# Decoder layer: the PLE embeddings parked in memory during the expert rounds, and y_a's half of the output product placed first

## The edit

- After the eighth part of the output product the first 6 MB of expert weights are issued (before: after the fourteenth). For that all eight parts of y_a come first, then the eight of y_b; banks and waits follow.
- The embeddings are stored to memory once they are complete. Their place takes the down matrices of experts 6 and 7, and they are loaded back behind the rows of the experts' results. The first three refills and three pairs of rounds are written out of their loops.
- ScalarE, and no longer VectorE, scales the rows for the gather. ScalarE issues their stores too.
- The square root of the last two tiles makes one of its three Newton turns ahead of the masks and two behind them. The small steps of the routing weights go behind the index lists, and their last part behind the rounds. ScalarE evicts the embeddings after it has scaled the last rows.
- Small scratch tensors lie elsewhere in SBUF, and logits alternate between two banks.

```diff
+    pw_dram = nc.dram_tensor("pw_rows", [P, NT * D], F32, kind="Internal").ap()
...
+        extra = work[:, 0:4096].rearrange("p (s b) -> p s b", s=2)
...
+        OUT_BANKS = ((2, 5, 0, 1, 2, 3, 0, 1), (2, 3, 0, 1, 2, 3, 0, 1))
...
+            def refill(pair, q, e, downs=True):
...
+                if not downs:
+                    return
                 sp.wait_ge(block_done, end)
...
-            def store_rows(t):
-                sp.wait_ge(xs_ready, t + 1)
-                sp.dma_start(hn_dram[t * P:t * P + P], xs[:, t % 2]).then_inc(st_hn[t % 2], 16)
-
-            for t in range(NT - 1):
-                store_rows(t)
-
-            sp.wait_ge(wo_done, 4 * NT - 2)
+            sp.wait_ge(wo_done, 2 * NT)
             load_gate(0)
...
             sp.wait_ge(ld_xg[0], 16)
             sp.wait_ge(pw_done, 2 * NT)
             load_up(5)
+            sp.wait_ge(pw_ready, 2 * NT)
+            sp.dma_start(pw_dram, work[:, 0:4096]).then_inc(st_pw, 16)
+            sp.wait_ge(ld_down[0], 64)
+            sp.wait_ge(st_pw, 16)
+            for c in range(2):
+                sp.dma_start(extra[:, :, c * D:c * D + D], down_v[6:8, :, c].rearrange("a p d -> p a d"))\
+                    .then_inc(ld_down[0], 16)
             sp.wait_ge(idx_ready, 1)
-            with sp.Fori(0, 4) as i:
+            refill(0, 0, 6, False)
+            refill(1, 1, 8)
+            refill(2, 2, 10)
+            with sp.Fori(1, 4) as i:
                 for pair in range(3):
                     refill(pair, 3 * i + pair, 6 * i + (6 + 2 * pair))
...
+            sp.dma_start(work[:, 0:4096], pw_dram).then_inc(ld_pw, 16)
...
                 last.then_inc(pp_done, 1)
 
-            pe.wait_ge(yblo_ready, 4)
-            output_part(0, 1, (4, 5))
-            squares_of_y_b()
-            output_part(0, 1, (6, 7))
-            output_part(1, 1, (4, 5, 6, 7))
-            transposes_of_p(0)
-            for t in range(1, NT - 1):
+            for n in range(2, 2 * NT):
+                if n >= 4:
+                    pe.wait_ge(ha_ready, (1, 1, 3, 4)[n - 4])
+                if n == 5:
+                    pe.wait_ge(yblo_ready, 4)
+                output_part(n, 0, (0, 1, 2, 3))
+                if n == 3:
+                    squares_of_y_b()
+                if n in (3, 5):
+                    transposes_of_p((n - 3) // 2)
+            transposes_of_p(2)
+            transposes_of_p(3)
+            for t in range(NT):
                 n = 2 * t
-                pe.wait_ge(yalo_ready, t + 1)
-                pe.wait_ge(h_ready, n - 1)
-                output_part(n, 0, (0, 1, 2, 3))
-                turned_h(t - 1)
+                pe.wait_ge(*((ha_ready, 5) if t == 0 else (ha_ready, 7) if t == 1 else (h_ready, n - 3)))
                 output_part(n, 1, (4, 5, 6, 7))
-                logits(t - 1)
...
-            output_part(n, 1, (4, 5, 6, 7))
-            output_part(n + 1, 1, (4, 5))
-            turned_h(NT - 1, (0,))
-            output_part(n + 1, 1, (6, 7))
+                if t:
+                    turned_h(t - 1)
+                pe.wait_ge(*((ha_ready, 6) if t == 0 else (ha_ready, 8) if t == 1 else (h_ready, n - 2)))
+                output_part(n + 1, 1, (4, 5))
+                if t == NT - 1:
+                    turned_h(t, (0,))
+                output_part(n + 1, 1, (6, 7))
+                if t:
+                    logits(t - 1)
             turned_h(NT - 1, (1,))
-            transposes_of_p(NT - 1)
             logits(NT - 1)
...
             with pe.Fori(0, first_rounds) as k:
                 expert_round(k, 0, 1)
-            with pe.Fori(0, NPAIR // 3) as i:
+            pair_rounds(1, 1, 1)
+            pair_rounds(2, 2, 1)
+            pair_rounds(3, 0, 2, [extra[:, s] for s in range(2)])
+            with pe.Fori(1, NPAIR // 3) as i:
                 for s in range(3):
                     pair_rounds(3 * i + s + 1, (s + 1) % 3, i + 1 + (s == 2))
...
+            def scaled_rows(t):
...
+                act_e.wait_ge(rsh_ready, t // 2 + 1)
+                if t >= 2:
+                    act_e.wait_ge(st_hn[t % 2], 16)
+                e_.activation(xs[:, t % 2].rearrange("p (k a) -> p a k", k=KD), h[:, t].rearrange("p (a k) -> p a k", k=KD),
+                              ACT.Copy, scale=rs[:, 1, t:t + 1]).then_inc(xs_ready, 1)
+                act_e.wait_ge(xs_ready, t + 1)
+                act_e.dma_start(hn_dram[t * P:t * P + P], xs[:, t % 2]).then_inc(st_hn[t % 2], 16)
+
+            for t in range(NT):
+                turned_p(t)
             for t in range(NT - 1):
                 if t:
                     upper_h(t - 1)
                 act_e.wait_ge(h_ready, 2 * (t + 1))
                 squares_of_h(t, slice(0, D), ss3[:, 1, t:t + 1], t + 1)
-                turned_p(t)
+                if t == 1:
+                    scaled_rows(0)
+                    scaled_rows(1)
...
+            scaled_rows(2)
+            scaled_rows(3)
 
             def embedded(n):
                 act_e.wait_ge(pw_done, n + 1)
                 e_.activation(pW[:, n // 2, n % 2 * 512:n % 2 * 512 + 512], ps[n % 4][:, :], ACT.Copy)\
                     .then_inc(pw_ready, 1)
 
-            embedded(0)
-            embedded(1)
+            for n in range(2 * NT):
+                embedded(n)
...
+            def rsqrt(dst, m, n, width, begin=True, turns=3):
...
-            def update(n, w, count):
+            def update(n, w):
...
+                dve.wait_ge(wo_done, 2 * NT * w + n + 1)
+                if w:
+                    dve.wait_ge(ha_ready, n + 1)
...
-            link(update(0, 0, 3))
-            link(update(1, 0, 3))
+            for n in range(4):
+                update(n, 0)
             dve.wait_ge(sb_done, 1)
             v.tensor_copy(ssab[:, 1], ps[6][:, 0:NT]).then_inc(sb_read, 1)
             dve.wait_ge(sb_read, 1)
             rsqrt(rsab[:, 1], ssab[:, 1], DA, NT)
+            for n in range(4, 2 * NT):
+                update(n, 0)
...
-            for t in range(NT - 1):
+            for t in range(NT):
                 n = 2 * t
...
+                update(n, 1)
                 if t:
                     lower_h(t - 1)
-                update(n, 1, 2 * n + 2 if t else 3).then_inc(h_ready, 1)
+                update(n + 1, 1)
                 if t:
                     raw_logits(t - 1)
...
+                if t == 1:
+                    dve.wait_ge(sq_done[1], 2)
+                    rsqrt(rs[:, 1, 0:2], ss3[:, 1, 0:2], D, 2)
+                    dve.sem_inc(rsh_ready, 1)
+                if t == 2:
+                    link(masks(0, 2))
             dve.wait_ge(sq_done[1], NT + 1)
             link(v.tensor_tensor(ss3[:, 1, NT - 1:NT], ssh[:, 0:1], ssh[:, 1:2], ALU.add))
-            rsqrt(rs[:, 1, NT - 1:NT], ss3[:, 1, NT - 1:NT], D, 1)
-            dve.sem_inc(rsh_ready, 1)
+            rsqrt(rs[:, 1, 2:4], ss3[:, 1, 2:4], D, 2, turns=1)
             raw_logits(NT - 1)
             masks(2, NT).then_inc(mb_ready, 1)
-
-            link(v.tensor_tensor(lgg[:, :, :], lgg[:, :, :], top_g[:, :].unsqueeze(2).broadcast_to([P, NT, NG]),
-                                 ALU.subtract))
-            v.tensor_tensor(lgg[:, :, :], lgg[:, :, :], rs[:, 1].unsqueeze(2).broadcast_to([P, NT, NG]), ALU.mult)\
-                .then_inc(ex_in, 1)
+            rsqrt(rs[:, 1, 2:4], ss3[:, 1, 2:4], D, 2, begin=False, turns=2)
+            dve.sem_inc(rsh_ready, 1)
             dve.wait_ge(pp_done, NT)
...
             dve.sem_inc(xgc_ready, 1)
+            dve.wait_ge(ex_out, 2)
...
+                    if n == 0:
+                        dve.wait_ge(ld_pw, 16)
```

More of the change, by code:

```diff
@@ L176, in hybrid_layer @@
         rrec = sb("rrec", [P, H * NT])
-        scratch = [work[:, 4096:7168], work[:, 8192:8960]]
-        used = [0, 0]
+        scratch = [work[:, 4096:6144], work[:, 3072:4096], work[:, 8192:8944]]
+        room = [2048, 1024 - 2 * NT * NCOL, 752]
+        used = [0, 0, 0]
         def tmp(*shape, dt=F32):
@@ L184, in tmp @@
                 n *= d
-            part = 0 if used[0] + n <= 3072 - 2 * NT * NCOL else 1
+            part = min(i for i in range(3) if used[i] + n <= room[i])
             at = used[part]
             used[part] += n
-            assert used[1] <= 752
             v = scratch[part][:, at:at + n]
@@ L193, in tmp @@
             return v.rearrange(f"p ({' '.join(names)}) -> p {' '.join(names)}", **dict(zip(names, shape)))
-        ohs_at, ohb_at = mem_at + 4 * (36864 + 4096), mem_at + 4 * (36864 + 7168 - 2 * NT * NCOL)
+        ohs_at, ohb_at = mem_at + 4 * (36864 + 4096), mem_at + 4 * (36864 + 4096 - 2 * NT * NCOL)
         used[0] = 1024
@@ L256, in hybrid_layer @@
         ld_wpg = [sem(f"ld_wpg{b}") for b in range(2)]
+        st_pw = sem("st_pw")
+        ld_pw = sem("ld_pw")
         ld_xg = [sem(f"ld_xg{b}") for b in range(2)]
@@ L265, in hybrid_layer @@
         xs_ready = sem("xs_ready")
-        xs3_ready = sem("xs3_ready")
         rsh_ready = sem("rsh_ready")
@@ L315, in hybrid_layer @@
```

(91 more changed lines are left out.)

37 lines of the change are left out of this document (removed).

## The computation

```python
y_a = rms_norm(mixer_a(u_a, v_a, g_v_a[i], w_s[i], b_s[i]), g_out_a[i])
y_b = rms_norm(mixer_b(q_b, k_b, v_b, g_q[i], g_k[i]), g_out_b[i])
h = h + jnp.concatenate([y_a, y_b], axis=-1) @ w_out[i]
hn = rms_norm(h, g_ffn[i]).reshape(b * s, d)
h = h + hier_moe(hn, w_group[i], w_expert[i], w_gate_e[i], w_up_e[i], w_down_e[i]).reshape(b, s, d)
gate = jax.nn.sigmoid(rms_norm(h, g_ple[i]) @ w_ple_gate[i])
h = h + (p[i] @ w_ple[i]) * gate
```

## Baseline

| | before |
|---|---|
| time, median of three | 563.71 us |
| time of the profiled execution | 563.88 us |
| its span | 562.1 us |
| TensorE busy | 484.4 us (86%) |
| VectorE busy | 248.1 us (44%) |
| ScalarE busy | 181.1 us (32%) |
| GpSimd busy | 77.2 us (14%) |
| memory read, written | 136.49 MB, 11.53 MB |

### Its profile

One profiled execution on the slowest core, in us unless ns is written; L12 is line 12 of the kernel. 1 busy time (PEld: TensorE's weight loads), 2 busy tenths in 40 slices (PEclk: granted clock), 3 DMA queues, 4 the chain that ended last, 5 costly groups with the idle time before them and its releaser, 6 DMA issues. The chain is left out here.

```text
span 562.1 us, 10543 instructions
## 1 busy us (share of the span) xinstructions
PE 484.4 (86%) x3917; PEld 323.8 (58%) x3918; DVE 248.1 (44%) x627; ACT 181.1 (32%) x376; POOL 77.2 (14%) x136
## 2 busy tenths in 40 slices
PE   6999999999988899978888889888966549729996
PEld 5888887777645688743444445445422224418885
DVE  4389753649767644774211111112110001147883
ACT  5454245656597101243111111111110001156230
POOL 2000000000000000002233333333330113310000
PEclk9999999999998999988999999999996779978999
DMA  8621404040190700699899999999999999958011
GB/s 327 171 94 57 150 1 150 0 150 1 18 358 1 262 38 37 236 403 379 331 415 424 422 422 424 368 418 370 390 420 424 425 425 424 403 197 349 36 41 75
DMA packets 41593, 141.03 MB, mean 251 GB/s; under 512 B 10816, under 2 KB 11840, under 8 KB 33376
## 3 DMA queue, kind: packets, MB, share of 16 engines
q1 hardware_dynamic: 36480, 131.77, 59.2%
q0 software_dynamic: 4800, 8.41, 4.0%
q10 hardware_dynamic: 288, 0.53, 0.2%
HBM read 136.49 MB, written 11.53 MB: 263 GB/s over the span
## 5 line engine op out<-in xcount | busy, mean ns | idle before, releaser
L892 PE MATMUL ps<-mem 128*32 128x256 f32 x1792 | 108.4, 396 | 28.6 <-DMA mem<-in_w_up_e 22.9
L892 PEld LDWEIGHTS ps<-mem 128*32 128x32 f32 x1792 | 64.4, 114 | 81.4 <-DMA mem<-in_w_up_e 27.7
L1557 DVE TENSOR_TENSOR mem<-mem,ps 128x128 f32<-128x128 f32 x28 | 8.1, 288 | 191.6 <-ACT mem L1170 191.6
L906 PE MATMUL ps<-mem 128*32 128x512 f32 x448 | 53.9, 597 | 12.8 <-ACT mem L1172 12.4
L613 PE MATMUL ps<-hi,hi 128*128 128x512 f32 x160 | 64.4, 402 | 0.0
L613 PE MATMUL ps<-hi,lo 128*128 128x512 f32 x160 | 62.6, 391 | 0.0
L613 PE MATMUL ps<-lo,hi 128*128 128x512 f32 x160 | 62.5, 390 | 0.0
L1170 ACT ACTIVATE mem<-ps 128x128 f32<-128x128 f32 x28 | 7.8, 277 | 113.7 <-PE ps L892 113.7
L1175 ACT ACTIVATE mem<-ps 128x512 f32 x28 | 16.7, 597 | 63.3 <-PE ps L906 63.3
L531 POOL DMA_INDIRECT mem<-hn_rows,gidx x4 | 4.2, 1045 | 224.3 <-DVE gidx L1528 217.4
L613 PEld LDWEIGHTS ps<-hi,hi 128*128 128x128 f32 x160 | 30.1, 188 | 6.8 <-DVE lo L1248 1.1
(11 more groups left out here) (230 smaller groups left out, 743.1 us busy)
## 6 DMA issues: line engine op xcount, KB each, us to landing
mem<-in_w_gate_e SPq DMA_DIRECT2D x13, 2048.0 KB, 20.1
mem<-in_w_up_e SPq DMA_DIRECT2D x13, 2048.0 KB, 25.4
mem<-in_w_down_e SPq DMA_DIRECT2D x26, 1024.0 KB, 23.0
raw<-in_w_in SPq DMA_DIRECT2D x4, 2048.0 KB, 8.1
mem<-in_w_up_e SPq DMA_DIRECT2D x6, 1024.0 KB, 12.7
mem<-in_w_gate_e SPq DMA_DIRECT2D x6, 1024.0 KB, 10.2
mem<-in_w_down_e SPq DMA_DIRECT2D x12, 512.0 KB, 12.4
raw<-in_w_out SPq DMA_DIRECT2D x2, 2048.0 KB, 7.7
```

Source lines behind the costliest of these rows:

```text
L892: last = mm(ps[0][64 * c + BLK * s:64 * c + BLK * s + BLK, 0:256], xgT[:, k % 4, at:at + BLK], two[s][:, 0:2, k * FF + c * P:k * FF + c * ...
L906: last = mm(ps[2][64 * half + BLK * s:64 * half + BLK * s + BLK, :], aT[:, 64 * c + BLK * s:64 * c + BLK * s + BLK], two[s][:, 2, c * D + ...
```

## Timing with the edit

The changed kernel takes 571.45 us, the median of six runs (568.88 to 572.81), against 563.56 us before: 7.9 us slower. The profiled execution of the changed kernel took 572.81 us, the longest of the six, with a span of 571.0 us.

The account below looks back on a forecast made before the run. TensorE was taken to pace the rounds from 267 to 418 us, waiting for expert weights until 497 us. y_a first, 1.0 us, plus Newton turns, 1.0, gave 2.0 us: 563.7 to about 561.6 us, range 558.4 to 564.7.

Parts of the forecast that it names:

- The pauses of DMA absorb the store: In the rounds, 267 to 418 us, DMA's short pauses absorb what is added, so round 0's start sets the end.
- The store costs 5.2 us: On the sync queue, the refills wait for the 2.1 MB store of embeddings, 5.2 us at 400 GB/s.
- slower ending: If pauses do not absorb the store, the DMA-bound stretch ends 3.2 us later, at 566.9 us; chance of slower 0.15.
- y_a first saves 1.0 us of TensorE's idle time: In the output product, y_a first fills part of TensorE's 1.98 us idle from 190 to 200 us; 1.0 us taken.
- Two Newton turns off the path save 1.0 us: Ahead of the masks, two of three turns leave the path; they took 1.2 us, of which 1.0 was taken.
- The early 6 MB are worth little: Earlier static loads gain little alone: DMA had pauses there and round 0 releases the first refill, at 270.70 us.
- the less crowded gather: Before round 0, earlier loads make the row gather less crowded, which matters only beyond what the embeddings allow; no gain counted.
- Round 0 sets the end: The end of the rounds follows round 0's start, as long as DMA's pauses absorb what is added; 2.0 us gained ahead.
- Reading the embeddings back costs nothing: The reload falls behind the loads of y, long before the first result needs the embeddings; cost nothing.

## Review

### Why the prediction was wrong

It forecast 561.6 us, a gain of 2.0 us, and the kernel became 7.9 us slower, at 571.45 us. The main cause is the parking of the embeddings in memory: with the parking alone taken out of the changed kernel the time was 563.17 us, within 0.3% of before. What the prediction said, step by step:

- *The pauses of DMA absorb the store.* This is the step that failed. The changed kernel waited on the sync queue for the store of 2.1 MB and only then issued the down matrices of experts 6 and 7 and the first refill, at 283.04 us instead of 270.70. The first round of experts 6 and 7, the fifth of 28, stalled for its weights (a wait of 7.20 us where 2.7 to 3.4 are usual), and the 28 rounds took 227.79 us, without the parking 220.98. Most pauses came too late for it. In the kernel before DMA moved 344 GB/s from 267 to 283 us, which against 421 GB/s is about 2.9 us of pauses (an estimate from these two rates); from 283 to 350 us it moved 421 GB/s and had none, and the next ones, at 390 GB/s, lay from 350 to 415 us. Counted from the first round, the changed kernel was 5.14 us behind the kernel without the parking at the fifth round and 5.08 at the 21st, at about 421 us. TensorE paces the rounds in this stretch (134.1 us busy of 151 in the kernel before), and a stall once made stayed. With the refill issued ahead of the wait for the store, the same traffic remaining, the time was 567.25 us and the rounds took 224.89. So 2.9 of the 6.8 us come from holding the queue. The other 3.9 us stay when the queue is free: 1.6 us arise at the second round, beside the store, and some 2.3 us from the 22nd on, where TensorE waits for weights. That both are the price of the 2.1 MB of added store is argued from where they appear, not shown by a run of its own.
- *The store costs 5.2 us.* It was sized by the rate of the loads, 400 GB/s. It took 12.6 us from issue to landing, beside a load of 1 MB and the gathers. The kernel before had shown slower stores: 3.0 us for 512 KB in a quiet stretch is 175 GB/s, and one in a busy stretch took 8.1 us. At 175 GB/s the 2.1 MB are 12.0 us. The prediction named a slower ending, 566.9 us, in which the refills wait for the store and the pauses do not absorb it; with 12.0 in place of 5.2 us it would have read 573.7 us. That mechanism is the one measured for a part of the loss, as told above. The Trainium skill, "DMA: Bandwidth & Descriptors", section "Anatomy of one DMA — SWDGE (gpsimd) path", gives a fit of about 2 us plus the bytes at 436 GB/s for one DMA issued by GpSimd. This store was issued on the sync queue; the fit carried over to it would be 6.8 us, an estimate, and the trace has 12.6 us, in a stretch shared with other transfers.
- *y_a first saves 1.0 us of TensorE's idle time.* In the changed kernel it saved none: TensorE idled 2.22 us from 190 to 200 us, before 1.98. The wait of the output product for VectorE (0.92 us) is gone, but the transposes of `p` wait 2.22 us for the load of `p`, before 1.06. This wait differs between the profiled executions of kernels with the same code up to there, from 1.10 to 2.23 us. The new order also brought a wait that the prediction did not look for. ScalarE took over the scaling of rows, about 2.1 us for each tile (before, it scaled only the last tile), ahead of an eviction that TensorE needed. TensorE waited 2.13 us; the granted clock of 230 to 240 us was 0.83, and behind the wait matmuls came every 0.43 us, at 1.2 GHz, instead of every 0.23 us, at 2.4 GHz. With the rows scaled behind that eviction (ScalarE's better order, in what follows), and no parking, the time fell from 563.17 to 560.04 us, 3.1 us. Without that wait the output product did become shorter: from the issue of the load of `p` to the sixteenth part it took 54.1 us before, 55.7 in the changed kernel and 52.5 with the rows scaled later and no parking. How much of this gain of 1.5 us is due to y_a first alone is open.
- *Two Newton turns off the path save 1.0 us.* They saved nothing, because they did not leave the path: VectorE makes them between the masks and the index lists, which wait for VectorE, and there it is 1.4 us from their start to the next step. What left that place were the small steps of the routing weights, 1.0 us. Even ahead of the masks only 0.1 us was gained, as VectorE waited 0.71 us for the last logits. From the last addition to `h` to the list of rows it took 18.25 us, before 17.43, so 0.8 us more; 0.7 us of this is a longer wait for the eight matmuls ahead of the list, which took 1.91 us at a granted clock of 0.50, before 1.23 us at 1.00.
- *The early 6 MB are worth little.* In the new order they were worth 3.4 us. With these loads held back until the fourteenth part of the output product, in the kernel without parking and with ScalarE's better order, the time went from 560.04 to 563.40 us. The rows of the last two tiles are now stored so late that the gather waits for the stores; with late loads store and gather share the engines with 12 MB of weights, and 13.85 us from the list to the first gate and up eviction become 16.99. Before the change this stage took 13.99 us, so the early loads pay back what the later stores cost. The prediction had named the less crowded gather, and priced it at nothing. The Trainium skill, the same page, section "Issuing engines are not separate DMA queues", says that DMAs of all issuing engines interleave on the same 16 engines; the trace agrees, with 3.6 us for a gather in the empty stretch and 5.6 us in the full one.
- *Round 0 sets the end.* Without the parking this held: 3.1 us gained ahead of round 0 were 3.1 us at the end. With the parking and ScalarE's better order the rounds took 1.2 us more (228.97 us), as the refill still waited for the store. *Reading the embeddings back costs nothing* is not settled: from the last gate and up eviction to the end it took 69.2 to 70.6 us with the reload and 69.0 to 70.4 us without. With the parking alone VectorE waited 3.21 us for rows of the experts' results that it waited 1.93 us for before, and with the refill ahead of the wait for the store 1.75 us.

So the early loads gain 3.4 us in the new order and ScalarE's order loses 3.1 us, which leaves it even with before, and the parking puts about 8 us on top. The new order without both, that is with late loads, ScalarE's better order and no parking, is even with before too (563.40 against 562.99 us): its stage from the list to round 0 is 3.0 us longer and its rounds 2.0 us shorter (220.49 against 222.54 us). Why the rounds are shorter in the new order without the parking is open.

### What to carry to other kernels

A queue that waits for a store blocks everything behind it; size the store by a store of the same trace, and issue what does not depend on it first. Before a buffer is won by moving data out, ask when the first refill is needed and whether the pauses of DMA lie ahead of that; a mean rate over the whole stretch does not tell it. Ask also whether bytes pace a later stretch: here part of the loss appeared there. Steps that are moved within one chain save nothing. When work moves to another engine, look in its timeline for what then stands behind it, and when loads move earlier, look at small transfers on the critical path that get an empty queue.

### What was unexpected of the hardware

A store of 2.1 MB from SBUF to memory took 12.6 us, in the kernel with the parking alone 12.3 us, while loads ran at about 420 GB/s. Row stores of 512 KB took 3.0 us in a quiet stretch and 8.1 us beside weight loads, and a gather 3.6 us against 5.6 us.

The granted clock did not follow the length of a wait alone. A wait of TensorE of 2.13 us was followed by eight matmuls 0.43 us apart (granted clock 0.50 from 232.4 to 234 us). The wait for the load of `p` was followed by a granted clock of 0.50 where it was 1.77 to 2.23 us (four kernels), and the clock stayed at 1.00 where it was 1.10 and 1.30 us (two kernels). With ScalarE's order put right in the changed kernel the clock stayed, and the eighth part of the output product came 19.3 us after the issue of that load; in the changed kernel, with the same code up to there, it fell, and the part came after 22.0 us. Ahead of the index matmuls TensorE idled 3.20 us in the changed kernel and 3.19 us in the changed kernel with ScalarE's order put right: the first then had 0.50 and took 1.91 us, the second had 1.00 and took 1.23 us.
